# Rewriting an eight-core decoder-layer kernel: transposed activations, interleaved query chunks, paired key tiles

## The chip, the cores and the metric

The kernel runs on the eight cores of one Trainium2 chip. All cores run the same program on their own data: core 2b + r computes half r of the tokens of batch element b. The metric is the device time in microseconds of the slowest core. In the profile PE is TensorE (PEld its weight loads), DVE is VectorE, ACT is ScalarE, POOL is GpSimd and SP is the engine that issues most transfers.

## The reference, cut to what matters

One decoder layer over x of 4 x 4096 x 2048 (float32). In short:

```
h = rms_norm(x, g1);  q, k, v, p = split(h @ w_in)          # 1024 columns each, 8 heads of 128
q, k = rms_norm per head
gate[s, n] = q[s] . mean(k of block n)                        # blocks of 256 keys
sel = top 3 of the past blocks;  keys used = sel blocks + own block (causal)
a = softmax(q k^T / sqrt(128) + rel_bias[bucket(distance)]) v
m = (mean over the last 2/4/8/16 tokens of p, minus p) @ pool_w * pool_scale
x = x + concat(a, m) @ w_out
u = rms_norm(x, g2) @ w_up                                    # 2 x 5632 columns
y = conv_b + conv_w[0] u[t-2] + conv_w[1] u[t-1] + conv_w[2] u[t]
x = x + (silu(y_gate) * y_val) @ w_down
```

## The kernel before

A small scheduler (`Sched.op`, line 82 on) appends instructions to each engine in program order and emits a semaphore wait for every tile that an instruction reads or overwrites; each engine works strictly in the order written. Between the four stages a `barrier` makes every engine wait for everything. All transfers are issued at line 114, by SP or, when they convert float32 to bfloat16, by POOL.

Each core is given 4096 tokens: its own 2048 and the 2048 before them (zeros for r = 0). It computes 2048 + 128 output tokens; the 128 extra ones (a "halo") are needed because the convolution looks back two tokens.

Stage 1 (lines 258 to 505) normalizes x in tiles of 128 tokens (`rmsnorm_tile`, L246 to L254), transposes each tile on TensorE (L330) and evicts it to `hnT` (L334, L339). Four groups of 1024 tokens then pass over eight slabs of `w_in`, 512 columns each: q and k as 128 x 512 matmuls (L382) with a per-head norm (L386, L395 to L403), v and p at L432. The w_in slabs are loaded again for each group. Pooling (L466 to L491) goes tile by tile: matmuls with a band matrix, an eviction, matmuls with `pool_w`, an eviction. k, q, v and m go to DRAM.

Stage 2 (lines 507 to 728) is the attention. Per head, four chunks of 512 queries meet 20, 24, 28 and 32 key tiles of 128, and the halo of 128 queries meets 16. One unit is one key tile: scores into one PSUM bank (L645), a matmul with the identity that adds the bias when the tile is near (L650), a matmul that adds the selection mask (L652), Exp on ScalarE (L706), p times v with 128 x 512 moving data (L713), and the sum of the probabilities for the softmax denominator as a running sum on VectorE (L721). Scores run two units ahead. The next head is loaded by `load_head`; its gate uses L542 to L584.

Stage 3 (lines 730 to 800) multiplies with `w_out` (L763), adds x, normalizes, transposes back (L783) and writes `hn2T` to DRAM.

Stage 4 (lines 803 on) runs twice, for 1024 tokens each (`Gf`): 44 steps j, each with 64 matmuls of 128 x 512 for gate and value (L887), and in the first pass 32 matmuls of 2 columns for the two tokens before (L865). ScalarE copies the result out (L892, L895), VectorE does the convolution (L901, L905, L908) and the product (L914). Then `w_down` (L950): 32 groups of 44 matmuls, an eviction (L960), four float32 transposes (L964) and the residual (L968).

The order inside a step of stage 2 is the part that the change reorders most:

```
if n + 2 < NU:
    scores(n + 2)
...
sch.op(ACT, lambda: nc.scalar.activation(
    out=PT[pk][:, 0:W], in_=ps[sbk][:, 0:W], func=AF.Exp, bias=bcol, scale=1.0),
    rd=["ps%d" % sbk, "bias31", "zcol"], wr=["PT%d" % pk])
...
sch.ops(PE, fns, rd=["PT%d" % pk] + ["vh%d_%d" % (i, a) for a in range(4)], wr=[c["pOk"]])
```

## Time and profile before

| | us |
|---|---|
| median of 3 runs | 4157.92 |
| lowest, highest | 4153.73, 4164.92 |
| span of the profiled execution (slowest core) | 4163.6 |
| spans of its eight cores | 4131.8 to 4163.6 |

The profiled execution's own time is its span on the slowest core, core 2, whose trace is read below. It is 5.7 us above the median of the runs. A span runs from a core's first to its last instruction. A mean duration of a matmul includes the time that it spends in the pipeline, so matmuls overlap in the trace; the pace is read from the distance between starts or from a run of many.

### The profile page before, as it was taken

To read this page: it belongs to the slowest core of one execution; us is meant where nothing else is said; L and a number is where in the kernel's file an instruction comes from. 1 tells how busy PE (TensorE), PEld (TensorE's weight loads), DVE (VectorE), ACT (ScalarE), POOL (GpSimd) and SP (SyncE) were. 2 spreads that over 40 slices of the span, in tenths; PEclk is the share of its full clock that TensorE was granted. 3 is DMA by queue.
4 is the path that set the end of the run, shared out by engine and by line. 5 is a ranking of instruction groups with operands and counts; after the bars stand their busy time and mean duration, and the time that the engine had idled before them with its cause. 6 is when DMAs were issued, how large, how long until landed. Compare 5 with 4: busy or idle time off the path is not lost.

```text
span 4163.6 us, 58743 instructions; the slowest of 8 cores (4131.8 to 4163.6 us)
## 1 busy us (share of the span) xinstructions
PE 3717.5 (89%) x19528; PEld 1742.4 (42%) x19528; DVE 2004.2 (48%) x3117; ACT 1433.4 (34%) x2354; POOL 518.9 (12%) x588
## 2 busy tenths in 40 slices
PE   4988998994788888887978999999997999999999
PEld 2433444442333333333433444444443444444444
DVE  3322222122688888882325777773001677776000
ACT  4442533403577777782221222221000222221000
POOL 1111100001000000000001111111221111111221
PEclk9999998997899999999988999999998999999999
DMA  8687755555511111105558777778896787878887
GB/s 201 142 153 144 144 107 81 95 89 87 94 41 40 41 41 41 41 1 193 154 145 103 73 72 72 72 72 96 110 154 111 67 80 72 81 73 94 114 113 114
DMA packets 760856, 397.21 MB, mean 95 GB/s; under 512 B 640496, under 2 KB 732144, under 8 KB 750832
## 3 DMA queue, kind: packets, MB, share of 16 engines
q0 software_dynamic: 634656, 292.24, 53.5%
q1 hardware_dynamic: 125904, 101.22, 8.5%
q8 instruction: 162, 2.65, 0.3%
q14 instruction: 134, 1.10, 0.1%
HBM read 541.94 MB, written 69.99 MB: 147 GB/s over the span
## 4 chain that ended last, share of the span: by engine, by line
PE 74%; DVE 8%; DMA 6%; ACT 6%; issue 4%; SPq 0%; POOL 0%; DVEq 0%; ACTq 0%; POOLq 0%
PE ps L887 28%; PE ps L950 14%; PE ps L382 9%; PE ps L432 8%; PE ps L763 6%; DVE sb_accP L721 6%; ACT sb_PT L706 3%; PE ps L713 2%; DMA sb_wub<-w_up 2%; PE ps L652 2%; PE ps L645 2%; DMA sb_vh<-v_s 1%; ACT sb_mst L491 1%; DMA sb_wdb<-w_down 1%; PE ps L865 1%
## 5 line engine op out<-in xcount | busy, mean ns | idle before, releaser
L887 PE MATMUL ps<-sb_hn2T,sb_wub 128*128 128x512 bf16 x5632 | 1232.2, 381 | 37.0 <-DMA sb_hn2T<-hn2T_s 26.2
L887 PEld LDWEIGHTS ps<-sb_hn2T,sb_wub 128*128 128x128 bf16 x5632 | 548.8, 98 | 699.4 <-issue 52.9
L950 PE MATMUL ps<-sb_gT,sb_wdb 128*128 128x512 bf16 x2816 | 621.6, 381 | 11.3 <-DVE sb_halo_st L921 5.0
L721 DVE TENSOR_TENSOR sb_accP<-sb_accP,sb_PT 128x512 f32<-128x512 f32 x800 | 553.2, 692 | 140.6 <-ACT sb_PT L706 74.0
L950 PEld LDWEIGHTS ps<-sb_gT,sb_wdb 128*128 128x128 bf16 x2816 | 276.2, 98 | 333.7 <-issue 17.7
L713 PE MATMUL ps<-sb_PT,sb_vh 128*128 128x512 bf16 x960 | 333.5, 364 | 89.2 <-ACT sb_PT L706 55.4
L382 PE MATMUL ps<-sb_hnT,sb_wsl 128*128 128x512 bf16 x1664 | 382.3, 385 | 2.5 <-issue 1.7
L432 PE MATMUL ps<-sb_wsl,sb_hnT 128*128 128x512 bf16 x1600 | 352.7, 383 | 7.6 <-DMA sb_wsl<-w_in 6.7
L645 PE MATMUL ps<-sb_qTh,sb_kTh 128*128 128x512 bf16 x960 | 342.7, 365 | 0.6 <-ACT sb_MT L584 0.6
L652 PE MATMUL ps<-sb_MT,sb_esel 128*128 128x512 bf16 x960 | 342.6, 365 | 0.0
L114 POOL DMA_DIRECT2D sb_wub<-w_up x176 | 203.3, 1160 | 1101.6 <-PE ps L887 1052.9
L706 ACT ACTIVATE sb_PT<-ps,sb_bias 128x512 bf16<-128x512 f32 x496 | 320.4, 682 | 52.3 <-PE ps L652 39.1
L968 DVE TENSOR_TENSOR sb_obuf<-ps,sb_x1g 128x512 f32<-128x512 f32 x64 | 44.2, 691 | 602.3 <-PE ps L964 492.7
L892 ACT ACTIVATE sb_ugb<-ps 128x512 f32<-128x512 f32 x176 | 105.3, 598 | 527.9 <-PE ps L887 527.9
L706 ACT ACTIVATE sb_PT<-ps,sb_zcol 128x512 bf16<-128x512 f32 x368 | 248.5, 685 | 101.1 <-DVE sb_accP L721 53.4
L895 ACT ACTIVATE sb_uvb<-ps 128x512 f32<-128x512 f32 x176 | 105.4, 599 | 502.5 <-PE ps L887 502.5
L382 PEld LDWEIGHTS ps<-sb_hnT,sb_wsl 128*128 128x128 bf16 x1664 | 163.8, 99 | 204.4 <-issue 16.8
L960 ACT ACTIVATE sb_yT<-ps 128x512 f32<-128x512 f32 x64 | 38.2, 597 | 610.4 <-PE ps L950 585.3
L432 PEld LDWEIGHTS ps<-sb_wsl,sb_hnT 128*128 128x128 bf16 x1600 | 157.0, 99 | 198.8 <-issue 15.9
L901 DVE TENSOR_SCALAR sb_yvb<-sb_uvb,sb_cw,sb_cb 128x512 f32<-128x512 f32 x176 | 147.5, 838 | 183.1 <-ACT sb_uvb L895 183.1
L713 PEld LDWEIGHTS ps<-sb_PT,sb_vh 128*128 128x128 bf16 x960 | 92.3, 99 | 260.7 <-issue 203.5
L114 POOL DMA_DIRECT2D sb_wdb<-w_down x128 | 135.8, 1075 | 490.0 <-PE ps L964 435.5
(110 smaller groups left out, 3410.6 us busy)
## 6 DMA issues: line engine op xcount, KB each, us to landing
sb_wub<-w_up POOLq DMA_DIRECT2D x176, 512.0 KB, 9.1
sb_wsl<-w_in POOLq DMA_DIRECT2D x112, 512.0 KB, 13.0
sb_wdb<-w_down POOLq DMA_DIRECT2D x128, 352.0 KB, 9.2
sb_xbuf<-xs POOLq DMA_DIRECT2D x24, 1024.0 KB, 12.5
sb_xo<-xs POOLq DMA_DIRECT2D x17, 1024.0 KB, 9.1
x_s<-sb_x1t SPq DMA_DIRECT2D x17, 1024.0 KB, 5.3
sb_x1g<-x_s POOLq DMA_DIRECT2D x8, 2048.0 KB, 19.0
out<-sb_obuf SPq DMA_DIRECT2D x8, 2048.0 KB, 16.0
```

The source lines that it names most:

```text
L114: q.h.dma_start(out=out, in_=in_).then_inc(sem, 16)
L382: fns = [lambda dc=dc: nc.tensor.matmul(ps[pa][:], W[:, dc, hh * 128:(hh + 1) * 128], hnT[:, dc, c * 512:(c + 1) * 512], start=(dc == 0), ...
L432: fns = [lambda dc=dc, ti=ti, pv=pv: nc.tensor.matmul(ps[pv][:], hnT[:, dc, ti * 128:(ti + 1) * 128], W[:, dc, :], start=(dc == 0), stop=( ...
L645: fns.append(lambda kt=kt, cs=cs: nc.tensor.matmul(ps[sbk][:, cs], kTh[i][:, kt * 128:(kt + 1) * 128], qTh[i][:, q0:q0 + nq], start=True, ...
L652: fns.append(lambda kt=kt, cs=cs: nc.tensor.matmul(ps[sbk][:, cs], esel[:, kt // 2, :], MT[i][:, q0:q0 + nq], start=False, stop=True))
L706: sch.op(ACT, lambda: nc.scalar.activation(out=PT[pk][:, 0:W], in_=ps[sbk][:, 0:W], func=AF.Exp, bias=bcol, scale=1.0), rd=["ps%d" % sbk, ...
L713: fns.append(lambda idx=idx, kt=kt: nc.tensor.matmul(c["pOap"][:, 0:nq], vh[i][:, kt, :], PT[pk][:, idx * nq:(idx + 1) * nq], start=(kt == ...
L721: sch.op(DVE, lambda: nc.vector.tensor_tensor(out=c["acc"][:, 0:W], in0=c["acc"][:, 0:W], in1=PT[pk][:, 0:W], op=ALU.add), rd=["PT%d" % pk ...
L763: fns.append(lambda cc=cc, src=src: nc.tensor.matmul(ps[bank][:], src[:, cc % 8, qi * 128:(qi + 1) * 128], wo_sb[:, cc, sl * 512:(sl + 1) ...
L887: fns = [lambda gv=gv, dc=dc, pbank=pbank, c=c, wi=wi: nc.tensor.matmul(ps[pbank][:], wub[wi][:, gv, dc, :], hn2T[:, dc, c * 512:(c + 1) * ...
L901: sch.op(DVE, lambda u=u, y=y, jj=jj, lo=lo: nc.vector.tensor_scalar(out=y[:], in0=u[:, lo:lo + 512], scalar1=cw[:, 2, jj:jj + 1], scalar2 ...
L950: fns = [lambda j=j: nc.tensor.matmul(ps[pa][:], wdb[wi][:, j, :], gT[:, j, c * 512:(c + 1) * 512], start=(j == 0), stop=(j == NJ - 1)) fo ...
```

## The change

The arithmetic of the reference stays; nearly every line is new. The host now hands over x transposed (`xT`, features on partitions), a copy of x for the residual (`xres`), all weights rearranged so that each transfer reads long rows, and takes a transposed output. Barriers are gone; tiles are placed by hand in one SBUF area and a tile waits for whatever used its bytes before.

- Tokens. A core takes every second chunk of 512 queries (4 of 8), each with the two tokens before it: 4 segments of 514 columns instead of 2176 tokens. The four chunks of a head meet 8, 16, 24 and 32 key tiles; the last four of each are trimmed to the causal part. The 8 halo queries of a head are done together (`halo_s`, `halo_o`), with 28 + 28 matmuls of 8 columns.
- Stage 1. `prep` scales x by g1 into a resident `hnT` of all 4096 tokens and sums squares on ScalarE and VectorE; there is no transpose. The factor 1/rms is applied to v and p when they are evicted; for q and k it goes into their own norm (an addition to the squares). Each w_in slab is loaded once: k and v of the first four heads in 8 groups while x arrives, then q in pieces of 257 columns, k, v, q, and p with pooling per 512 tokens (`pool_mix`: 3 + 3 band matmuls per 128 channels into two banks, evictions of 258 and 256 columns, then `pool_w` in 16 matmuls of 257 columns).
- Attention. A unit is two key tiles in two PSUM banks with one Exp over up to 1024 columns; two such pairs alternate (`sp`), and scores run one unit ahead. The probabilities are the stationary operand and v, with a column of ones appended, the moving one (129 columns), so that the denominator comes out of the matmul; the running sum on VectorE is gone. Results take turns in three PSUM banks (`ob`), are divided (`fin_half`) and transposed (`fin_tr`). The bias table of a head is loaded as float32 (`bst`) and converted on VectorE (`load_b`).
- Output and MLP. The output projection works on `mix` with w_out stationary, six pieces of 342 or 343 columns per 128 features, keeps `hn2` resident and sums squares. The up projection uses three pieces per 1028 columns; 1/rms is multiplied in by VectorE during eviction; the centre tap of the convolution moves to ScalarE; convolution instructions are 1024 wide, with one buffer each for gate and value. The down projection has no transposes.

The diff, cut to its core (indentation reduced):

```diff
-        fns.append(lambda kt=kt, cs=cs: nc.tensor.matmul(
-            ps[sbk][:, cs], kTh[i][:, kt * 128:(kt + 1) * 128], qTh[i][:, q0:q0 + nq],
-            start=True, stop=False))
-        if near:
-            j = (D0 + 384) // 128
-            fns.append(lambda j=j, cs=cs: nc.tensor.matmul(
-                ps[sbk][:, cs], ident_b[:], bTh[i][:, j, 0:nq], start=False, stop=False))
-        fns.append(lambda kt=kt, cs=cs: nc.tensor.matmul(
-            ps[sbk][:, cs], esel[:, kt // 2, :], MT[i][:, q0:q0 + nq], start=False, stop=True))
...
-    if u["kts"][0] == 0:
-        sch.op(DVE, lambda: nc.vector.tensor_copy(out=c["acc"][:, 0:W], in_=PT[pk][:, 0:W]),
-               rd=["PT%d" % pk], wr=[c["acck"]])
-    else:
-        sch.op(DVE, lambda: nc.vector.tensor_tensor(
-            out=c["acc"][:, 0:W], in0=c["acc"][:, 0:W], in1=PT[pk][:, 0:W], op=ALU.add),
-            rd=["PT%d" % pk, c["acck"]], wr=[c["acck"]])
...
-            if Gf == 0:
-                fns = []
-                for gv in range(2):
-                    for dc in range(16):
-                        fns.append(lambda gv=gv, dc=dc, wi=wi: nc.tensor.matmul(
-                            ps[7][:, gv * 2:gv * 2 + 2], wub[wi][:, gv, dc, :], hn2Th[:, dc, :],
-                            start=(dc == 0), stop=(dc == 15)))
...
-            fns = [lambda k=k: nc.tensor.transpose(
-                ps[pt][:, k * 128:(k + 1) * 128], yT[e2][:, k * 128:(k + 1) * 128], ident_f[:])
...
+def prep(g, dc):
+    n = xuse[0]
+    i = n % NX
+    xuse[0] += 1
+    a = g % 2
+    c0 = g * 512
+    sch.op(DVE, lambda: nc.vector.tensor_scalar(
+        out=hnT[:, dc, c0:c0 + 512], in0=xp[i][:], scalar1=g1[:, dc:dc + 1], scalar2=None, op0=ALU.mult),
+        rd=["xp%d" % i, "g1_t"], wr=["hnT/%d/%d" % (g, dc)])
+    if dc == 0:
+        sch.op(ACT, lambda: nc.scalar.activation(out=acc[a][:], in_=xp[i][:], func=AF.Square),
+               rd=["xp%d" % i], wr=["acc%d" % a])
+    else:
+        j = dc % 2
+        sch.op(ACT, lambda: nc.scalar.activation(out=sqx[j][:], in_=xp[i][:], func=AF.Square),
+               rd=["xp%d" % i], wr=["sqx%d" % j])
+        sch.op(DVE, lambda: nc.vector.tensor_tensor(out=acc[a][:], in0=acc[a][:], in1=sqx[j][:], op=ALU.add),
+               rd=["sqx%d" % j, "acc%d" % a], wr=["acc%d" % a])
...
+    stats_a(g)
+    for u in range(8):
+        if u == 1:
+            stats_b(g)
+        if u < 4:
+            job_qk(2, u, g, g * 512, 512, k_s, g * 512, gqk[:, 1:2])
+        else:
+            job_v(4, 4 * g + u - 4)
+        if g + 1 < 8:
+            prep(g + 1, 2 * u)
+            prep(g + 1, 2 * u + 1)
+        flush(1 if u < 4 else 0)
+        if g == 7 and u == 3:
+            load_slab(0)
...
+    fa = [mm(3, 0, 17, ptail[:, cs], bandT[:, c, g, :], True, False),
+          mm(3, 2, 143, P[:, 0, cs], bd[:, g, :], False, False),
+          mm(3, 130, 128, P[:, 1, cs], bandA[:, g, 0:128], False, True)]
+    fb = [mm(4, 0, 15, P[:, 1, cs], bandA[:, g, 128:143], True, False),
+          mm(4, 0, 143, P[:, 2, cs], bandA[:, g, :], False, False),
+          mm(4, 128, 128, P[:, 3, cs], bandA[:, g, 0:128], False, True)]
+    rk = ["ptail", "pt%d" % q2, "bandA_t", "bandT_t", bdk]
+    sch.ops(PE, fa, rd=rk, wr=["ps3"])
+    sch.op(DVE, lambda: nc.vector.tensor_copy(out=mxd[:, c4, 0:258], in_=bank(3, 0, 258)),
+           rd=["ps3"], wr=["mxd/%d" % c4])
...
+    sch.dma(SP, kTh[i][:], k_s[h], rd=[("qk", 1, h, g * 512) for g in range(8)], wr=["kTh%d" % i])
...
+def load_b(h):
+    i = h % 2
+    sch.dma(SP, bst[:], btab_d[h], wr=["bst"])
+    sch.op(DVE, lambda: nc.vector.tensor_scalar(out=bTh[i][:], in0=bst[:], scalar1=b31[:, h:h + 1],
+                                                scalar2=None, op0=ALU.subtract),
+           rd=["bst", "b31_t"], wr=["bTh%d" % i])
...
+    for n in range(4 * c + 4):
+        if n < 4 * c + 2:
+            parts = [(2 * n, 0, 0), (2 * n + 1, 512, 0)]
+        elif n == 4 * c + 2:
+            parts = [(2 * n, 0, 0), (2 * n + 1, 512, 128)]
         else:
+            parts = [(2 * n, 0, 256), (2 * n + 1, 256, 384)]
...
+    sch.op(ACT, lambda: nc.scalar.activation(out=PT[p3][:, 0:w], in_=psp[sp][:, 0:w], func=AF.Exp,
+                                             bias=zcol[:], scale=1.0),
+           rd=["ps%d" % (2 * sp), "ps%d" % (2 * sp + 1), "zcol"], wr=["PT%d" % p3])
+    for half in range(2):
         fns = []
+        b = ob(h, c, half)
+        for (kt, o, qs) in u["parts"]:
+            for qt in (2 * half, 2 * half + 1):
+                if qt * 128 < qs:
+                    continue
+                x0 = o + qt * 128 - qs
+                oo = (qt % 2) * 129
+                fns.append(lambda kt=kt, x0=x0, oo=oo, b=b, st=(kt == 0 and qt % 2 == 0),
+                           sp_=(kt == 8 * c + 4 + qt): nc.tensor.matmul(
+                    bank(b, oo, oo + 129), PT[p3][:, x0:x0 + 128], vh[i][:, kt, :], start=st, stop=sp_,
+                    skip_group_check=True))
...
+    return OB[(2 * (4 * h + c) + half) % 3]
...
+    if k == 2 and h + 1 < NH:
+        load_kq(h + 1)
+        load_v(h + 1)
+        load_b(h + 1)
+    if ui + 1 < NU:
+        scores(ui + 1)
+    pv(ui)
+    if u["n"] == 4 * c + 2:
+        fin_half(h, c, 0)
+    if u["n"] == 4 * c + 3:
+        fin_half(h, c, 1)
+        after(ui + 2, lambda h=h, c=c: fin_tr(h, c))
...
+    b = n % 8
+    fns = [lambda cc=cc: nc.tensor.matmul(bank(b, 0, w), wo[m % 3][:, cc, :], mix[gi][:, cc, o:o + w],
+                                          start=(cc == 0), stop=(cc == 15)) for cc in range(16)]
+    sch.ops(PE, fns, rd=["wo%d" % (m % 3)] + mixk[gi], wr=["ps%d" % b])
+    out_post(n, m, gi, o, w, b)
...
+    for (o, w) in PIECES:
+        b = fbank()
+        bs.append(b)
+        fns = [lambda dc=dc: nc.tensor.matmul(bank(b, 0, w), wub[i][:, gv, dc, :],
+                                              hn2[gf][:, dc, o:o + w], start=(dc == 0), stop=(dc == 15))
+               for dc in range(16)]
...
+    for (o, w), b in zip(PIECES, bs):
+        sch.op(DVE, lambda: nc.vector.tensor_tensor(
+            out=uf[:, o:o + w], in0=bank(b, 0, w), in1=s2[:, gf * GC + o:gf * GC + o + w], op=ALU.mult),
+            rd=["ps%d" % b, "s2/%d_%d" % (gf, o)], wr=[uk])
+    sch.op(ACT, lambda: nc.scalar.activation(
+        out=y[:], in_=u[:, :, 2:514], func=AF.Identity, bias=cb[:, jj:jj + 1],
+        scale=cw[:, 2, jj:jj + 1]), rd=[uk, "cw_t", "cb_t"], wr=[yk])
+    for tap in (1, 0):
+        sch.op(DVE, lambda: nc.vector.scalar_tensor_tensor(
+            out=y[:], in0=u[:, :, tap:tap + 512], scalar=cw[:, tap, jj:jj + 1], in1=y[:],
+            op0=ALU.mult, op1=ALU.add), rd=[uk, "cw_t", yk], wr=[yk])
+    if gv == 0:
+        sch.op(ACT, lambda: nc.scalar.activation(out=y[:], in_=y[:], func=AF.Silu), rd=[yk], wr=[yk])
+sch.op(DVE, lambda: nc.vector.tensor_tensor(
+    out=gT[:, j, :], in0=yg[:].rearrange("p c w -> p (c w)"), in1=yv[:].rearrange("p c w -> p (c w)"),
+    op=ALU.mult), rd=["y0_%d" % gf, "y1_%d" % gf], wr=["gT/%d" % j])
```

## Rows read from the trace of the kernel before

**Rows 1.** The page: busy time, share of the span and instructions of each engine.

```profile
PE 3717.5 (89%) x19528; PEld 1742.4 (42%) x19528; DVE 2004.2 (48%) x3117; ACT 1433.4 (34%) x2354; POOL 518.9 (12%) x588
```

**Rows 2.** Windows: stretches of core 2, busy time, granted clock, DMA share, GB/s.

```profile
core 2: us, PE busy (x) PEld busy (x) DVE busy (x) ACT busy (x) POOL busy (x), PEclk, DMA share, GB/s
0.00:79.00 79.00, 18.30 (x128) 11.21 (x128) 25.80 (x28) 30.33 (x49) 7.98 (x16) 1.00 0.84 216
79.00:966.00 887.00, 808.12 (x4098) 381.39 (x4096) 237.82 (x301) 320.87 (x538) 91.11 (x128) 0.96 0.62 116
966.00:1060.00 94.00, 24.84 (x241) 17.87 (x242) 21.49 (x41) 30.00 (x65) 20.14 (x38) 0.61 0.77 134
1060.00:1875.00 815.00, 707.15 (x3592) 315.13 (x3590) 663.05 (x1102) 627.98 (x976) 36.00 (x66) 0.97 0.19 39
1875.00:2206.00 331.00, 259.27 (x1394) 124.19 (x1395) 85.76 (x87) 82.87 (x136) 19.18 (x28) 0.91 0.60 170
2206.00:2856.00 650.00, 645.01 (x4193) 310.48 (x4192) 471.57 (x792) 152.17 (x265) 101.06 (x88) 0.99 0.74 72
```

**Rows 3.** The chain that ended last: start, length, what.

```profile
847.13 110.68 PE ps L432 x512
...
2887.44 9.50 PE ps L950 x44
2897.37 9.50 PE ps L950 x44
...
3202.91 16.55 PE ps L887 x64
```

**Rows 4.** Timeline of attention: two of eleven consecutive 128-column matmuls, start and duration.

```profile
1181.75 0.22 PE L645 MATMUL ps<-sb_qTh,sb_kTh 128*128 128x128 bf16 x1
...
1182.31 0.22 PE L650 MATMUL ps<-sb_bTh,sb_ident_b 128*128 128x128 bf16 x1
```

**Rows 5.** Timeline of attention: from scores to Exp, from Exp to the next matmul.

```profile
1060.60 0.63 PE L652 MATMUL ps<-sb_MT,sb_esel 128*128 128x512 bf16 x1
...
1061.33 0.69 ACT L706 ACTIVATE sb_PT<-ps,sb_bias 128x512 bf16<-128x512 f32 x1 [34.03 <-PE ps L652]
...
1305.32 1.49 ACT L706 ACTIVATE sb_PT<-ps,sb_zcol 128x512 bf16<-128x512 f32 x2 [2.27 <-DVE sb_accP L721]
...
1306.15 0.38 PE L713 MATMUL ps<-sb_PT,sb_vh 128*128 128x512 bf16 x1 [1.41 <-ACT sb_PT L706]
```

**Rows 6.** Groups by line and shape: count, busy us, mean ns of one.

```profile
L721 DVE TENSOR_TENSOR sb_accP<-sb_accP,sb_PT 128x512 f32<-128x512 f32 x800 | 553.2, 692 | 140.6 <-ACT sb_PT L706 74.0 <-DVE sb_accP L721 4.1 <-DVE sb_accP L718 0.5
...
L706 ACT ACTIVATE sb_PT<-ps,sb_zcol 128x512 bf16<-128x512 f32 x368 | 248.5, 685 | 101.1 <-DVE sb_accP L721 53.4 <-ACT sb_PT L706 20.2 <-PE ps L652 12.9
...
L905 DVE SCALAR_TENSOR_TENSOR sb_ygb<-sb_ugb,sb_cw,sb_ygb 128x512 f32<-128x512 f32 x176 | 132.3, 752 | 19.0 <-DVE sb_ygb L901 0.9
...
L901 DVE TENSOR_SCALAR sb_ygb<-sb_ugb,sb_cw,sb_cb 128x512 f32<-128x512 f32 x176 | 97.0, 551 | 86.6 <-ACT sb_ugb L892 80.4 <-DVE sb_uvb L872 0.4
...
L491 ACT ACTIVATE sb_mst<-ps,sb_zcol,sb_pscale 128x128 bf16<-128x128 f32 x136 | 61.6, 457 | 172.9 <-PE ps L484 160.8 <-DMA mT_s<-sb_mst 0.8
...
L671 ACT ACTIVATE sb_rec<-sb_lnd,sb_zcol 128x512 f32<-128x512 f32 x32 | 23.1, 721 | 4.0 <-ACT sb_lnd L668 0.7
...
L671 ACT ACTIVATE sb_rec<-sb_lnd,sb_zcol 128x128 f32<-128x128 f32 x8 | 3.2, 401 | 0.7
...
L674 DVE TENSOR_TENSOR sb_aT<-ps,sb_rec 128x128 bf16<-128x128 f32 x8 | 2.3, 292 | 5.0 <-ACT sb_rec L671 5.0
```

**Rows 7.** DMA issues: KB each (of the destination), median us to landing.

```profile
sb_wub<-w_up POOLq DMA_DIRECT2D x176, 512.0 KB, 9.1
...
sb_kTh<-kT_s SPq DMA_DIRECT2D x8, 1024.0 KB, 5.3
```

**Rows 8.** Timeline between stages 1 and 2: first load, first Exp.

```profile
1000.20 0.33 SPq L114 DMA_DIRECT2D sb_kTh<-kT_s  x1
...
1024.91 0.69 ACT L706 ACTIVATE sb_PT<-ps,sb_bias 128x512 bf16<-128x512 f32 x1 [1.25 <-PE ps L652]
```

More of the change, by code:

```diff
@@ L64, in _deps @@
     def _deps(self, q, rd, wr):
+        for b in rd:
+            self._begin(b)
+        for b in wr:
+            self._begin(b)
         for b in rd:
```

1579 lines of the change are left out of this document (797 added, 782 removed).

## Prediction

> **What bounds the kernel now.** I read the page's totals first: TensorE is busy 89% of the span, VectorE 48%, ScalarE 34% [rows 1]. Then windows by stage, to see where the other 11% lies [rows 2]. The up projection is solid TensorE work at full clock. Lost time sits in four places: the first 79 us, in which TensorE only transposes; the 94 us between stages 1 and 2, in which it works 25 us; attention, where it is busy 707 of 815 us with VectorE at 663; and stage 3 with its entry into the MLP, 259 of 331. Third, the chain of waits, for the pace of a solid stretch: 110.68/512 gives 216.2 ns per 512-column matmul, at the 2.4 GHz level [rows 3]. Eleven 128-column ones in a row start 56 ns apart, though the weights change each time [rows 4]. So the pace is 1.3 ns + 0.42 ns a column: 145.3 ns for 343 columns, 109.2 for 257, 55.5 for 129. TensorE bounds, so I price the change as TensorE time per stage, and check at each stage whether VectorE, ScalarE or a transfer takes over.
>
> Other prices [rows 6]. VectorE, one of two inputs float32: 159 ns + 1.04 ns a column (692 at 512, 292 at 128), so 516 at 343; the fused multiply-add 752 at 512, so 1284 at 1024; 0.11 us of idle time ahead of each that follows another (19.0/176). ScalarE: 0.83 ns a column (721 against 401), so an Exp of 1024 is 685 + 427 = 1112, and an Identity with a scale and a bias read per partition 457 at 128, so 1200 at 1024.
>
> **Stage 1, before 966 us.** Removed: the transposes, the q and p of a whole 128-token halo tile, three of four passes of w_in loads. Kept: k and v, 64 jobs each of 16 matmuls (3.46 us). First phase, 8 groups of 4 k jobs (3.46 + 0.22 for the norm's matmul) and 4 v jobs: 28.6 us a group, 229. VectorE in a group: 16 scalings at 0.55, 15 sums at 0.69, four times at most 1.44 for the k norm, 0.7 for statistics: 25.6 us, so hidden, but if it costs 20% more the phase is VectorE's; ends 229 and 246. Lead-in: 4 MB of x and 4 MB of w_in must land; at the first window's 216 GB/s [rows 2] (float32 counted as read 8 MB, as written 6) that is 28 to 37 us, less the jobs done on the way: 30 (ends 20 and 45) in place of 79. Then q: 64 x (16 x 109.2 + 109 ns) = 119; k: 32 x 3.68 = 118; v: 32 x 3.46 = 111; p: 34 x 3.46 = 118. Each `pool_mix` makes TensorE wait: about 1.1 us for the last eviction of p, four rounds of about 1.0 (band matmuls 0.14, pipeline and signal 0.27, eviction of 258 columns 0.43, signal 0.14), then 16 matmuls behind ScalarE evictions of 0.56, about 3; 8.5 us, and about 2.5 lost to the lower clock after it (a pause took the clock to a mean of 0.61 between the stages [rows 2], and after another one 64 matmuls took 16.55 us against 13.84 [rows 3]): 8 x 11 = 88 (ends 50 and 115). Small waits (a slab, the tail tile's bytes) 10. Stage 1: 30 + 229 + 119 + 118 + 111 + 118 + 88 + 10 = 823.
>
> **Into attention.** Before, 24.7 us pass from the first load to the first Exp [rows 8]; the rest of the 94 is pooling at the end and a later wait for v, which is now one long-row load. SP issues the load of k behind the last store of m, so the chain stays exposed. VectorE must now convert the bias table before the gate, and the table is fourth in SP's queue: +8. 33 (ends 25 and 50). Attention starts at 856 instead of about 1025.
>
> **Attention.** Per head, scores and their bias and mask parts fall to 90,112 columns (191 matmuls, 38.1 us); p times v is 296 matmuls of 129 columns (16.4); halo, gate and transposes about 5. That is 59.5 us of TensorE against 864 units of three to four 512-column matmuls before. VectorE's 800 sums of 692 ns go. ScalarE: 32 Exp of 1112, 4 of 1002, 4 of 575, about 45 us with the rest: no bound. The new limit is the alternation: PV(n) waits for Exp(n), and scores run only one unit ahead. From the last score matmul's pace to Exp takes 0.17 (duration 0.38 against 0.216) + 0.10, from Exp to PV 0.15 [rows 3, 5]. Two units cannot take less than PV 0.44 + scores 0.86 + 0.27 + 1.11 + 0.15 = 2.83 us, 1.41 each against 1.31 of TensorE; that binds in 18 far units a head, while a near one (1.74 of TensorE) hides it. Sum per head: 18 x 1.41 + 3 x 1.53 + 11 x 1.74 + 4 x 1.40 + 4 x 0.74 + 5 = 62.5 us; 8 heads 500 (ends 476, all hidden, and 530).
>
> The next head's loads are new on the path. SP can issue k, q, v and the table only when head h - 1 is finished, 3.6 MB behind each other; one MB of k lands in 5.3 us [rows 7], so the table lands after about 13 us. Its conversion stands in VectorE's order ahead of `fin_half` of chunk 0, and that frees the PSUM bank which chunk 1 needs for its second half, about 7 us into the head. TensorE, PV first and all behind it, then waits about 8 us, and 2 more at the lower clock; 6 heads (the first two loads meet free buffers): 60 (ends 0, if four transfers overlap fully, and 100). Attention: 560, ending at 1416. Before it ended at 1875.
>
> For p times v the Trainium skill (TensorE: Matmul & The Clock Gate, section Back-to-back issue gap) speaks against this change: in a stream of weight load and matmul it gives about 81 ns for 128 columns. By it 2,368 matmuls would cost 60 us more. The trace disagrees: such pairs run at 55 ns [rows 4].
>
> **Output projection.** 1,536 matmuls of 343: 223 us, plus 2; VectorE (two of 0.52 per 2.3 us piece) and ScalarE hide. There is no entry wait, since `hn2` never leaves the chip: 331 becomes 225, to 1641.
>
> **MLP.** Up: per j 96 x 145.3 = 13.95 us against 64 x 216.2 = 13.84 + halo; 88 of them 1228. VectorE in one j, strictly in order with single buffers: twice [3 x 516 of eviction, gaps, wait of 1.2 + 0.2 for ScalarE's centre tap, 2 x 1284] + 1.23; with 0.1 a gap 13.2 us. Only 5% of cover: at gaps of 0.2 it is 14.3. I take it as hidden (ends 0 and +85). Weights: 2 MB a step landed in 9.1 us [rows 7] under 13.95; rows are now longer, so hidden. Down: 64 x 9.50 = 608 [rows 3]; the 0.43 between groups, the transposes, goes. Two handovers from up to down at 6.3 us (the last eviction, tap, sums, product) + 2.5 of clock: 18. End 8. MLP: 1862; before, from 2206 to the end, 1958.
>
> **Sum.** 823 + 33 + 560 + 225 + 1862 = 3503, and about 7 of clock recovery elsewhere: 3510, against the profiled 4163.6. That execution is 5.7 us above the median, within what I can resolve. A difference under 0.3% (12 us) cannot be told from no change here.
>
> **Rivals.**
> - VectorE bounds the up projection. For: 13.2 of 13.95, a chain with a wait on ScalarE in it; against: gaps of 0.11 are what VectorE shows now [rows 6]. At 14.9 us a step: 88 x 0.95 = +84, 3595. Chance 0.15.
> - Attention is slower than counted: loads late by 15 instead of 8, or far units at 1.6; +42 and +28: 3580. Chance 0.10. If p times v were paced by its weight loads, 89 ns each on average (1742.4/19528 [rows 1]), it would cost 2,368 x 33.5 ns = 79 more, 3590; chance 0.03, since the loads hide in [rows 4]. The Trainium skill's rule above is of this kind.
> - Head loads land early and pooling overlaps: -60 and -35: 3415. Chance 0.09.
> - Slower than before: TensorE, denser now on all cores, is granted a lower mean clock. Its work is about 3,250 us at full clock; the total passes 4163 when the mean falls under 3250/3903 = 0.83, a third of the time at 1.2 GHz. Against: [rows 2] show 0.99 in 650 us of unbroken work, the 2.4 GHz level; the low figures stand where TensorE had paused. At 0.81 it gives 4270. Chance 0.03. The Trainium skill (same page, section The HAM clock gate) says that dense work on three cores of a die brings a 13/16 clock. By that rule this rival would hold; the trace, with eight cores in solid work, does not show it.
> - The forecast, TensorE-bound everywhere but in the waits named: 0.60, with a range of its own of 3440 to 3570.
>
> Faster holds in all but the clock rival and a remainder: 0.96; same 0.01; slower 0.03. The range runs from 3410 (head loads and pooling hidden) to 3690 (VectorE's bound, late loads and the upper ends of stage 1 together).
>
> **What would show it.** The first k matmul near 12 us, attention's first Exp near 856; no L330-like transposes; far units 1.4 us apart; in heads 2 to 7 a pause near the fifth unit, released by VectorE's `fin_half` behind the table; j steps of 13.95 us with TensorE unbroken. Steps above 14.2 us with VectorE full mean the first rival; no pause in the heads means that I mis-sized the loads. Wrong altogether: a clock under 0.9 in the up projection, or weight loads that land later than 14 us.

## The result

The changed kernel takes 3635.5 us (the middle of four, 3625.2 to 3637.7) against 4157.9: a ratio of 0.873, 95% interval 0.870 to 0.876. Forecast were 3510, with a range of 3410 to 3690. So direction and range held, and the point was about 125 us too low. Executions in which the cores of a die ran at a lower granted clock (one of five of the changed kernel: 0.82 on cores 0 to 3, 4153 us) are left out of every time and ratio here, and the profiled one of run 12 was such a one. The profiled execution of the changed kernel took 3633.6, with a span of 3632.2 on core 1; the forecast's terms are set against this one.

The page's totals, which answer to [rows 1]:

```profile
span 3632.2 us, 57785 instructions; the slowest of 8 cores (3601.6 to 3632.2 us)
## 1 busy us (share of the span) xinstructions
PE 3360.0 (93%) x21710; PEld 1969.0 (54%) x21710; DVE 1387.2 (38%) x2246; ACT 1132.4 (31%) x1482; POOL 162.6 (4%) x305
```

TensorE's busy time fell by 357 us and its share rose from 89 to 93%: of the span 4163.6 - 3632.2 = 531 us went, more than of the work, so idle time went too. Where, the windows by stage say (columns as in [rows 2]):

```profile
0.00:50.00 50.00, 5.59 (x12) 1.30 (x12) 15.32 (x39) 10.79 (x17) 5.10 (x13) 1.00 0.91 182
50.00:277.00 227.00, 224.04 (x1047) 104.42 (x1048) 150.79 (x293) 142.33 (x250) 1.77 (x4) 1.00 0.68 162
...
590.00:673.00 83.00, 60.02 (x529) 52.32 (x527) 25.71 (x68) 41.08 (x98) 4.60 (x8) 0.90 0.46 82
673.00:870.00 197.00, 170.72 (x864) 80.94 (x864) 49.96 (x98) 34.08 (x61) 5.08 (x6) 0.87 0.12 25
870.00:914.00 44.00, 2.73 (x34) 2.06 (x33) 8.79 (x25) 3.22 (x5) 3.44 (x5) 0.50 0.92 269
914.00:1525.00 611.00, 513.49 (x4731) 308.62 (x4731) 120.70 (x374) 346.67 (x351) 0.00 (x0) 0.96 0.13 42
1525.00:1766.00 241.00, 226.98 (x1540) 150.60 (x1540) 87.75 (x180) 97.55 (x186) 8.99 (x17) 0.98 0.84 172
...
2699.60:3316.50 616.90, 616.07 (x4224) 411.49 (x4222) 404.96 (x482) 154.47 (x132) 46.52 (x88) 1.00 0.47 78
```

Against before, attention falls from 815 to 611 us (VectorE from 663 busy us to 121), the output projection from 331 to 241, all that stands ahead of attention from 1060 to 914, the MLP from 1958 to 1866. Those four are 204 + 90 + 146 + 92 = 532 us, the whole gain. What is left of idle time sits in attention (98 us), in the first 50 us (44), in the 44 us at 870 (41), in p and pooling from 673 to 870 (26) and in 590 to 673 (23). The list of TensorE's waits names them:

```profile
PE psp L430 <- DVE hnT L372: 47.3, 11, 27.3
PE psp L845 <- DVE rec L856: 43.2, 6, 8.0
PE psp L690 <- DVE qh L689: 41.9, 8, 36.2
PE psp L845 <- ACT PT L832: 41.9, 76, 1.3
PE psp L557 <- DVE hnt L611: 17.0, 1, 17.0
PE psp L1095 <- DVE gT L1068: 12.6, 2, 6.3
PE psp L574 <- DVE mxd L583: 10.1, 24, 0.7
PE psp L443 <- DVE sqb L437: 9.3, 3, 4.9
PE psp L574 <- DVE pt L560: 9.0, 8, 1.5
```

(us in all, times, longest.) From the top: the lead-in (k's matmuls for the scaled x), six pauses in attention, the gate before head 0, the alternation of p times v with Exp, the tail tile of p, the two hand-overs from up to down, the pooling's evictions, q's norm, and the pooling's wait for the last eviction of p.

The second line is the pause that the forecast had described. Two answers of one stretch show it; first VectorE's timeline at the start of head 1 (start, length):

```profile
992.64 0.42 DVE L868 COPY mix<-psp 128x512 bf16<-128x512 bf16 x1 [2.85 <-PE psp L865]
1002.18 1.27 DVE L669 TENSOR_SCALAR bTh<-bst,b_t 128x2016 bf16<-128x2016 f32 x1 [9.12 <-DMA bst<-btab]
1003.37 0.17 DVE L856 RECIPROCAL rec<-psp 128x2 f32<-128x2 f32 x1
```

and then TensorE's:

```profile
1004.21 0.59 PE L845 MATMUL psp<-vh,PT 128*128 128x129 bf16 x4 [7.97 <-DVE rec L856]
1004.60 0.63 PE L799 MATMUL psp<-qTh,kTh 128*128 128x512 bf16 x1
1005.02 0.63 PE L808 MATMUL psp<-MT,esel_t 128*128 128x512 bf16 x1
...
1008.55 0.38 PE L808 MATMUL psp<-MT,esel_t 128*128 128x512 bf16 x1
1008.76 0.38 PE L799 MATMUL psp<-qTh,kTh 128*128 128x512 bf16 x1
```

VectorE stands at the table's conversion from 993 to 1002, because the load has not landed. The reciprocal behind it comes late, the PSUM bank stays taken, and TensorE stands for 8 us. Behind the pause the 512-column matmuls start 0.42 us apart until about 1008; then 0.21. The granted clock of the two stretches is 0.50, the 1.2 GHz level, and 1.00, the 2.4 GHz level:

```profile
1004.20:1008.00 3.80, 3.79 (x21) 2.40 (x22) 0.42 (x1) 0.92 (x1) 0.00 (x0) 0.50 0.00 0
1008.30:1012.00 3.70, 3.70 (x30) 2.19 (x29) 0.42 (x1) 1.63 (x2) 0.00 (x0) 1.00 0.00 0
```

Two far units, later in the same head:

```profile
1043.83 0.62 PE L845 MATMUL psp<-vh,PT 128*128 128x129 bf16 x8
1044.29 0.38 PE L799 MATMUL psp<-qTh,kTh 128*128 128x512 bf16 x1
...
1045.40 0.62 PE L845 MATMUL psp<-vh,PT 128*128 128x129 bf16 x8
...
1046.72 0.62 PE L845 MATMUL psp<-vh,PT 128*128 128x129 bf16 x8
```

From 1043.83 to 1046.72 are 2.89 us for two units, against 2.83 forecast, and eight matmuls of 129 columns with eight weight loads take 0.46, about 57 ns each ([rows 4] had 56 at 128). One row of the loads answers to [rows 7]: weights of the up projection land in 6.2 us now, not 9.1.

```profile
wub<-w_up POOLq DMA_DIRECT2D x176, 512.0 KB, 6.2
```

### The profile page after: what moved, and what is told of

Same layout as the page of the kernel before. It is cut to its first block, busy times and chain, and to the rows that moved or that the text cites. A ratio compares the mean times of both kernels' runs of the same rounds, so it can differ in the third digit from the quotient of the medians.

```text
span 3632.2 us, 57785 instructions; the slowest of 8 cores (3601.6 to 3632.2 us)
## 1 busy us (share of the span) xinstructions
PE 3360.0 (93%) x21710; PEld 1969.0 (54%) x21710; DVE 1387.2 (38%) x2246; ACT 1132.4 (31%) x1482; POOL 162.6 (4%) x305
## 4 chain that ended last, share of the span: by engine, by line
PE 80%; DMA 8%; ACT 4%; issue 3%; DVE 3%; SPq 0%; DVEq 0%; ACTq 0%; POOL 0%; POOLq 0%
PE psp L1043 34%; PE psp L1095 17%; PE psp L430 8%; PE psp L466 4%; PE psp L845 4%; PE psp L557 3%; PE psp L799 3%; PE psp L808 3%; DMA xr<-xres 3%; DMA bst<-btab 3%; ACT PT L832 2%; PE psp L803 1%; DMA xp<-xT 1%; DMA q_s<-stg 1%; DVE x1t L958 1%
## 5 line engine op out<-in xcount | busy, mean ns | idle before, releaser
L1043 PE MATMUL psp<-hn,wub 128*128 128x343 bf16 (+1 forms) x8448 | 1234.5, 309 | 7.7 <-ACT hn L963 7.7
L1043 PEld LDWEIGHTS psp<-hn,wub 128*128 128x128 bf16 x8448 | 824.2, 98 | 418.1 <-issue 8.4
L1095 PE MATMUL psp<-gT,wdb 128*128 128x512 bf16 x2816 | 611.8, 381 | 12.6 <-DVE gT L1068 12.6
L1063 DVE SCALAR_TENSOR_TENSOR y<-u,cw_t,y 128x1024 f32<-128x1024 f32 x352 | 452.1, 1284 | 281.7 <-ACT y L1059 263.2
L1095 PEld LDWEIGHTS psp<-gT,wdb 128*128 128x128 bf16 x2816 | 276.3, 98 | 347.8 <-issue 18.2
L430 PE MATMUL psp<-hnT,wsl 128*128 128x257 bf16 (+1 forms) x2048 | 364.0, 333 | 50.0 <-DVE hnT L372 47.3
L832 ACT ACTIVATE PT<-psp,zcol 128x1024 bf16<-128x1024 f32 (+1 forms) x320 | 329.2, 1048 | 219.3 <-PE psp L808 212.6
L1056 DVE TENSOR_TENSOR u<-psp,s 128x343 f32<-128x343 f32 x528 | 270.6, 513 | 129.9 <-PE psp L1043 100.6
L799 PE MATMUL psp<-qTh,kTh 128*128 128x512 bf16 (+3 forms) x640 | 234.5, 369 | 0.0
L984 PE MATMUL psp<-mix,wo 128*128 128x343 bf16 (+1 forms) x1536 | 226.8, 311 | 6.3 <-DVE x1t L958 6.2
```

Of the source, the lines that this page charges most:

```text
L430: fns = [lambda dc=dc: nc.tensor.matmul(bank(b, 0, w), W[:, dc, hh * 128:(hh + 1) * 128], hnT[:, dc, lo:lo + w], start=(dc == 0), stop=(dc ...
L799: fns.append(lambda kt=kt, o=o, qs=qs, w=w, last=not (near or masked): nc.tensor.matmul(psp[sp][:, o:o + w], kTh[i][:, kt * 128:(kt + 1) * ...
L832: sch.op(ACT, lambda: nc.scalar.activation(out=PT[p3][:, 0:w], in_=psp[sp][:, 0:w], func=AF.Exp, bias=zcol[:], scale=1.0), rd=["ps%d" % (2 ...
L984: fns = [lambda cc=cc: nc.tensor.matmul(bank(b, 0, w), wo[m % 3][:, cc, :], mix[gi][:, cc, o:o + w], start=(cc == 0), stop=(cc == 15)) for ...
L1043: fns = [lambda dc=dc: nc.tensor.matmul(bank(b, 0, w), wub[i][:, gv, dc, :], hn2[gf][:, dc, o:o + w], start=(dc == 0), stop=(dc == 15)) fo ...
L1056: sch.op(DVE, lambda: nc.vector.tensor_tensor(out=uf[:, o:o + w], in0=bank(b, 0, w), in1=s2[:, gf * GC + o:gf * GC + o + w], op=ALU.mult), ...
```

## The experiments

Twelve kernels ran. Runs 1 to 8 and 11 each alter one thing in the changed kernel (run 8 needs a second, named there). "Stage" is read in the trace, from the first to the last of the matmuls named, on the slowest core of each profiled execution. The eight cores don't agree in every stage, so the next column has the medians of all eight, changed kernel and run. The ratio is to the kernel before, with its interval.

| run | stage read | changed kernel | run | medians of eight cores | ratio [interval] |
|---|---|---|---|---|---|
| changed kernel | | | | | 0.873 [0.870, 0.876] |
| 1 table first | attention | 607.0 | 553.5 | 591.5, 553.1 | 0.861 [0.855, 0.868] |
| 2 p times v later | attention | 607.0 | 568.0 | 591.5, 556.7 | 0.864 [0.859, 0.868] |
| 3 twelve q buffers | start of p | 678.5 | 649.1 | 677.2, 649.8 | 0.864 [0.860, 0.869] |
| 4 pooling between tiles | p to first scores | 237.0 | 200.9 | 237.2, 199.1 | 0.864 [0.858, 0.869] |
| 5 eight x buffers | output projection | 232.7 | 224.5 | 231.2, 228.6 | 0.873, no interval |
| 6 VectorE loaded | MLP | 1866 | 1964 | 1867, 1965 | 0.896 [0.893, 0.898] |
| 7 head 0 early | last p tile to scores | 54.9 | 18.6 | 54.6, 18.6 | 0.868 [0.862, 0.875] |
| 8 no ones column | attention | 607.0 | 717.7 | 591.5, 713.9 | 0.905 [0.899, 0.911] |
| 9 runs 1 to 5 and 7 | attention | 607.0 | 510.8 | 591.5, 510.9 | 0.829 [0.828, 0.830] |
| 10 run 9, p times v twice | attention | 510.8 (run 9) | 617.7 | 510.9, 619.6 | 0.857 [0.855, 0.858] |
| 11 constant later | end of first k job | 52.2 | 52.9 | 52.0, 52.5 | 0.873 [0.870, 0.876] |
| 12 run 9, 11, x1 buffers | whole | | | | 0.827 [0.825, 0.829] |

**Run 1, the pauses.**

```diff
+                load_b(h + 1)
                 load_kq(h + 1)
                 load_v(h + 1)
-                load_b(h + 1)
```

> The bias table of the next head is loaded first of the four head loads, ahead of k, q and v. Theory: the six pauses of 7 to 8 us in heads 1 to 6 come from VectorE, which stands at the table's conversion behind the late table and so delays the reciprocal that frees a bank; the table's own buffer is free a head earlier, so the wait should go whole: TensorE's idle time released by the reciprocal falls from 43 us to under 5, heads last 71 to 72 us instead of 79, and with 1 to 2 us of clock after each pause the time falls by 45 to 60 us, to about 3585. Rival: the table is only one of four transfers of 3.6 MB, and k, q and v, now behind it, are as late for the gate at unit 20: the pause moves, and the time falls by less than 12 us.

Attention fell by 53.5 us between the slowest cores, and the waits for the reciprocal left the list. k, q and v, now behind the table, are waited for nowhere. In the window from head 1 to the end this is all that TensorE waits for:

```profile
PE psp L845 <- ACT PT L832: 36.3, 65, 1.3
PE psp L690 <- DVE qh L689: 5.0, 6, 0.8
```

The theory holds: on core 1 it was 43 us of pauses and 10 of low clock behind them (a granted clock of 0.96 in attention before, 0.99 in this run). The forecast had 60 for the same thing. Core 1 had it worst: on the other seven the same six pauses made 24 to 35 us, and the median of attention fell by 38. The pause follows the table's landing: 11.9 us after its issue in the median on core 1, 8.7 on core 5, where the pauses made 24.1. The whole time fell by 46 us, to 3589.6.

**Run 2, the alternation.**

```diff
         scores(0)
+        exp_u(0)
+        scores(1)
...
             if ui + 1 < NU:
-                scores(ui + 1)
+                exp_u(ui + 1)
+            if ui + 2 < NU:
+                scores(ui + 2)
             pv(ui)
```

> p times v of unit n is issued behind the scores of unit n + 2 instead of n + 1 (three p buffers are there already). Theory: the alternation of TensorE and ScalarE is the rest of the attention's idle time, 42 us before p times v in pairs and 1.1 to 1.3 us behind each copy of the mask rows; with the lag two far units need 2.62 us of TensorE and 2.4 us of the chain, so pairs go from 2.89 to about 2.65 and the time falls by 35 to 50 us, to about 3595; the six pauses stay. Rival: the far units are slow in TensorE itself (weight loads that don't hide, half-clock stretches): TensorE's waits for Exp go, its busy time rises instead, and the time falls by less than 12 us.

Attention fell by 39.0 us between the slowest cores, by 35 in the median. The first of TensorE's waits in this stretch:

```profile
PE psp L848 <- DVE rec L859: 43.7, 6, 7.8
PE psp L690 <- DVE qh L689: 8.4, 7, 1.5
PE psp L808 <- ACT PT L829: 7.3, 7, 1.1
PE psp L799 <- ACT PT L829: 3.3, 8, 0.4
```

Of 41.9 us behind Exp 10.6 are left, and the pauses stand as they did, so the two causes are separate. The gain is more than the far units' share of the forecast (18 x 0.10 a head, 14 us in all), since the halo and the mask copies also sit in the alternation: in the changed kernel's timeline 14 of the 76 waits behind Exp follow a copy of the mask rows and make 16.9 us, and 8 follow the halo's Exp and make 4.9; the other 54 make 20.2.

**Run 3, the stores of q.**

```diff
+        stq = [at("stq%d" % i, 167936 + 1024 * i, [128, 512], BF16) for i in range(12)]
...
+            so, sk = (stq[k % 12], "stq%d" % (k % 12)) if wide[0] else (stg[i3], "stg%d" % i3)
...
-                sch.dma(SP, dst[head, :, col:col + w], stg[i3][:, 0:w], rd=["stg%d" % i3],
+                sch.dma(SP, dst[head, :, col:col + w], so[:, 0:w], rd=[sk],
                         wr=[("qk", s // 2, head, col)])
```

> The normalized q (and the second half of k) go out through 12 buffers instead of 3. Theory: while a slab of w_in is loaded, a store of 257 columns takes 10 us and more to land, three buffers cover only 3 x 1.87 us, and TensorE stands behind VectorE: 34 us in the two q passes and up to 17 us before the tail tile of p. 12 buffers cover 22 us, so q jobs keep their 1.87 us: 35 to 50 us less, about 3595. Rival: it isn't the delay of a store but the rate of the queue beside the slab: the stores back up, 12 buffers fill as 3 did, and less than 15 us are won.

The first p tile comes 29.4 us earlier, a little under what was expected; the whole run is about 33 us shorter. In the changed kernel VectorE waited for these stores, between 277 and 685 us:

```profile
DVE stg L451 <- DMA q_s<-stg: 18.7, 5, 6.8
DVE hnt L611 <- DMA q_s<-stg: 14.1, 1, 14.1
```

In run 3 they are down to one wait of 0.8 us; TensorE's wait for the tail tile fell from 17.0 to 3.2 us and that for q's norm from 9.3 to 1.1. The stores are late where a slab is loaded beside them: of the loads and stores in run 3 from 270 to 660 us, two rows for the same store, the first four at the end of the first phase, while slab 0 comes in:

```profile
k_s<-stq SPq DMA_DIRECT2D x32, 128.0 KB, 1.9
k_s<-stg SPq DMA_DIRECT2D x4, 128.0 KB, 9.8
```

(KB each, median us to landing.) It was delay, not rate: buffers cured it.

**Run 4, pooling between the tiles of p.**

```diff
+                    if len(prev) == 2 and t == 0:
+                        pool_out(*prev.pop(0)[:2])
+                    if prev:
+                        pool_round(*prev[-1], t)
...
-                pool_mix(s, c)
+                prev.append((s, c, q2, s - 6))
```

> The pooling's band rounds of one chunk are issued between the p tiles of the next chunk, one round behind each tile, and its last matmuls a tile later. Theory: of the 9.6 us that each of eight poolings takes, TensorE works 2.8 (24 band matmuls of 574 columns in four rounds, 16 matmuls of 257), and the rest is the eviction chain between VectorE and TensorE; the tiles fill it, and 7 of 8 poolings fall to about 3 us: 45 to 55 us less, about 3585. Rival: VectorE, which must evict tile and round one behind the other, or the clock keeps the period: less than 15 us.

From the first to the last p tile 182.1 us became 139.8: the 33 tiles in it are 114.2 at 3.46, so the seven poolings in between cost 9.7 us each before and 3.7 now. After the last tile it is 6 us longer, as one more half of a pooling drains there. Together -36 (-38 in the median), less than the 45 to 55 expected, by that drain and by the 0.9 us above TensorE's work that each pooling keeps.

**Run 5, the residual x.**

```diff
-            sch.dma(SP, xr[n % 4][:, 0:w], xres[m, :, gi * GC + o:gi * GC + o + w], wr=["xr%d" % (n % 4)])
+            sch.dma(SP, xr[n % 8][:, 0:w], xres[m, :, gi * GC + o:gi * GC + o + w], wr=["xr%d" % (n % 8)])
...
-                    load_xr(n + 3)
+                    load_xr(n + 7)
```

> The residual x of the output projection is loaded seven pieces ahead into eight buffers, instead of three ahead into four. Theory: a piece takes 2.3 us and a load lands after 6.7 us in the median, so three ahead has no margin: VectorE waits 26.7 us for it, the eight banks give out, and the stage takes 241 us where TensorE needs 227; with seven ahead the waits go and the time falls by 10 to 14 us. Rival: the stage loses its time at its entry and its end (first banks, the hand-over to the up projection behind ScalarE), not to these loads: VectorE's waits fall, the time by less than 5 us.

The waits went, and a gain isn't shown. On the slowest core the stage's matmuls take 224.5 us, TensorE's work alone, against 232.7 on core 1 of the changed kernel. But cores 4 to 6 of the changed kernel take 225 to 226 without the edit, and four cores of run 5 take 231 to 232 with it; the medians are 3 us apart. In the whole time (3628.8 and 3631.9 us) nothing can be told from the spread of the runs either, as the rival had it. The hand-over to the MLP behind ScalarE stays, 8.8 us against 8.0. VectorE's 26.7 us of waits for these loads went, on every core, and waits for the stores of the sum came, 11.1 us here and 16 to 25 on the other cores:

```profile
DVE x1t L958 <- DMA x_s<-x1t: 11.1, 4, 5.2
```

**Run 6, VectorE's cover in the up projection.**

```diff
-                    for tap in (1, 0):
+                    for tap in ((1, 0) if gf == 0 and gv == 1 else (1, 0, 0)):
```

> One fused multiply-add of 1024 columns on VectorE is added per step of the up projection in the first half of the query columns (the gate part's tap 0 is added twice), and two per step in the second half (both parts' tap 0 twice); so the convolution isn't the reference's. Theory of the prediction: VectorE's chain of a step is 12.8 us (it waits 1.1 us a step for TensorE now) under TensorE's 14.0; one more operation of 1.28 + 0.11 us brings it to about 14.2, so the first half grows from 622 us by 5 to 15 us; two bring it to 15.6, so the second half grows from 617 us by 65 to 75 us: about +80 in all, 3715. Rival: the wait for TensorE isn't slack that can be filled (VectorE waits for ScalarE's centre tap for 3 us a step, and what is added there is hidden): less than 25 us in all.

The MLP grew by 98 us, the first half by 18 (628 to 646, of which 12 is the hand-over to down), the second by the rest. The cover is as thin as the forecast's first rival had it: one operation of 1.39 us in a step is almost covered, two aren't. The changed kernel's own wait of VectorE for TensorE tells the cover without an experiment; it is in its list of waits from 1766 to 3316 us:

```profile
DVE u L1056 <- PE psp L1043: 100.6, 87, 1.9
```

100.6 / 88 = 1.14 us a step. Under load the hand-overs grow too: TensorE's two waits for the product before down took 12.6 us and now take 39.8.

**Run 7, head 0 early.**

```diff
+        def early(step):
+            if step == 0:
+                load_kq(0)
+                sch.dma(SP, bst0[:], btab_d[0], wr=["bst0"])
+            elif step == 2:
+                sch.op(DVE, lambda: nc.vector.tensor_scalar(out=bTh[0][:], in0=bst0[:], scalar1=b31[:, 0:1],
+                                                            scalar2=None, op0=ALU.subtract),
+                       rd=["bst0", "b31_t"], wr=["bTh0"])
+                load_v(0)
+                gate_a(0)
...
+                if s == 7 and c < 3:
+                    early(c)
```

> Head 0's k, q and bias table are loaded while the second half of p is still computed (their place is free after the first half), the table through a buffer of its own, v behind its conversion; VectorE takes the block sums of k then too, and the masks of the gate are loaded ahead of the last pooling. Theory: of the 44 us between pooling and the first scores, some 30 are the loads in one queue behind the last store of m and the sums of k; the gate itself, with its transposes, remains: 12 to 18 us, so 25 to 32 us less, about 3608. Rival: the gate's own chain (VectorE's maxima, the copies of the mask rows, the clock after the pause) is most of the 44: less than 12 us.

From the last p tile to the first scores 18.6 us instead of 54.9: 36.3 less, more than expected, and 18.6 to 19.9 on every core. The masks' loads and the bias table's wait went too, which may be the rest of the gain; no run parts them. The gate's chain and the last pooling are what remains. The interval of the ratio overlaps that of the changed kernel, so this rests on the stage; the middle of the times is 3603.0 us.

**Run 8, the ones column undone.**

```diff
+                    sch.op(DVE, lambda: nc.vector.tensor_tensor(out=aout, in0=aout, in1=pin, op=ALU.add),
+                           rd=["PT%d" % p3, "accS%d" % a2], wr=["accS%d" % a2])
...
-                            bank(b, oo, oo + 129), PT[p3][:, x0:x0 + 128], vh[i][:, kt, :], start=st, stop=sp_,
+                            bank(b, oo, oo + 128), PT[p3][:, x0:x0 + 128], vh[i][:, kt, 0:128], start=st, stop=sp_,
...
+            fns = [lambda t=t: nc.tensor.matmul(bank(b, t * 129 + 128, t * 129 + 129),
+                                                accS[i2][:, 256 * half + 128 * t:256 * half + 128 * t + 128],
+                                                ones_f[:, 0:1], start=False, stop=True, skip_group_check=True)
+                   for t in range(2)]
```

> The ones column of v is not used: VectorE sums the p tiles over the key tiles (two additions of up to 512 columns a unit, as the kernel before did, in 4-byte numbers), and two one-column matmuls a half chunk make the denominators. Theory: VectorE is busy 16 of 79 us in a head; the sums add about 72 x 0.65 = 45 us, so it stays under TensorE, but its order now puts the reciprocals, the gate's work and the table's conversion behind sums: some 1 us more at each half chunk and in the gate, 20 to 60 us in all, 3655 to 3700. Rival A: hidden entirely, less than 12 us: then the ones column as such gave nothing, and the gain came from the smaller units. Rival B: VectorE's sums pace the units as before (2 x 0.69 + 0.2 = 1.6 us a far unit against 1.44): 100 us and more.

The run also takes each half chunk's reciprocal one unit later (not in the cut above), since the sums must be complete first; what that does alone no run shows. Rival B held: attention is 110.7 us longer, 122 in the median. Groups, the window and then waits of that stage, from 920 and from 990 us to its end:

```profile
L843 DVE TENSOR_TENSOR accS<-accS,PT 128x512 f32<-128x512 f32 (+3 forms) x602 | 391.3, 650 | 103.0 <-ACT PT L833 54.1 <-DVE accS L843 2.3 <-DVE mix L883 0.2
```

```profile
920.00:1636.00 716.00, 565.62 (x4958) 350.95 (x4957) 512.67 (x1003) 346.81 (x348) 0.00 (x0) 0.89 0.10 35
```

```profile
ACT PT L833 <- DVE accS L843: 104.2, 53, 10.4
...
PE psp L866 <- DVE accS L843: 66.1, 28, 8.7
```

VectorE is busy 513 of 716 us, 391 of them with the sums, and yet sets the pace: Exp waits for a p buffer until VectorE has summed it, and the one-column matmuls wait for the last sum. Part of the cost shows in TensorE: its busy time in the stage rose from 513 to 566 us, at a granted clock of 0.89 against 0.96. Undone alone, the ones column is worth 111 us in the changed kernel, more than half of the 204 that attention won, and it is paid with one more column in 128 on TensorE. What the larger units and the fewer columns are worth by themselves no run took apart, and the gains of the other three stages are read from the windows alone.

**Runs 9 and 10, all six edits, and p times v twice.**

> The six edits that each took time off are put together: the table first, p times v one unit later, 12 buffers for q, pooling between the p tiles, eight buffers for the residual, head 0 loaded early. Theory: the waits are separate, so the stage times add: attention 607 less 53 less 39 = 515 us, close to its TensorE work of about 510; p and the way into attention 237 less 36 less 36 = 165; q and the tail tile 28 less; output projection 8 less. In all about 200 us: 3435, with 3420 to 3460. Rival: some of them cover the same time (the pause at the table and the alternation both fall on p times v; pooling's end and the early head both lie before the first scores): 3480 to 3530.

Run 9 took 3443 us, a ratio of 0.829: better than both kernels. The stages add, up to some 8 us: attention 510.8 (515 expected), TensorE 96% busy. The 8 us expected of the output projection are missing: with its hand-over it takes 242 us again on core 1 and 231 to 240 on the others, against 234 to 246 in the changed kernel. VectorE now waits for the stores of x1, which still have four buffers:

```profile
DVE x1t L994 <- DMA x_s<-x1t: 30.0, 14, 5.1
```

Run 10 differs from it by `for rr in range(2):` around the matmul of p times v, started in the first pass only.

> On top of all six edits every matmul of p times v is issued twice into the same sums; numerator and denominator double together, so the output stays the reference's. It prices the 2,368 matmuls of 128 by 129 that load new weights each time, in a stage where TensorE has little left to wait for. Theory of the prediction: 55.5 ns each, so the attention grows by 131 us, less the little idle time that the second pass fills: 115 to 135. Rival: weight loads pace them, by 81 to 89 ns each: 192 us and more.

Attention grew by 106.9 us, 45 ns for each of 2,368 matmuls, far from 192 (108.7 in the median). In the timeline 16 of them start within 0.91 us, 57 ns apart. 45 instead of 57 means that the second pass filled time that had been idle; the windows show 7 us of that (21.5 to 14.8), the other 20 I can't place, though gaps shorter than the modelled end of a matmul count as busy.

**Run 11, the constant in front.** VectorE's first waiting instruction is the product that makes `gqs`; the run issues it before `q_slab(0)` instead of in `load_consts`.

> On the changed kernel alone, one operation is moved: VectorE's product of a 128 x 1 constant (the q gain by the head scale, line 319) is issued ahead of the first q job instead of ahead of the first scaling of x. Theory: it stands first in VectorE's order and waits until 24.1 us for a load of 1 KB that is issued behind five x tiles and beside two slabs, though the first x tile is there at 7.6; the x buffers come free only then, so the next x tiles are late too (10.2 us more). Without it the first k matmul comes at 10 to 14 us instead of 27.3, the first job is through at 36 to 42 us instead of 52, and the time falls by 10 to 16 us, to about 3624. Rival: the lead-in is a matter of bytes: 4 MB of x and two slabs at 160 to 190 GB/s are not there before 45 us, so the first matmul moves, but the first job's end doesn't: less than 4 us.

My theory fell. TensorE's timeline of this run:

```profile
20.77 1.86 PE L427 MATMUL psp<-hnT,wsl 128*128 128x512 bf16 x4 [20.77 <-DVE hnT L369]
42.29 1.87 PE L427 MATMUL psp<-hnT,wsl 128*128 128x512 bf16 x4 [19.66 <-DVE hnT L369]
46.28 1.86 PE L427 MATMUL psp<-hnT,wsl 128*128 128x512 bf16 x4 [2.13 <-DVE hnT L369]
51.20 1.86 PE L427 MATMUL psp<-hnT,wsl 128*128 128x512 bf16 x4 [3.06 <-DVE hnT L369]
```

The first four matmuls moved from 27.3 to 20.8, but the second four wait for the next x tiles until 42.3 (42.1 before), and the whole is the same. The sixth x tile is issued at 13.9 us now, 11 us earlier, and is scaled at 39.2. The transfer engines are 95% busy in the first 30 us of the run, and 94% in the changed kernel; the run's line:

```profile
0.00:30.00 30.00, 1.86 (x4) 0.43 (x4) 5.64 (x17) 4.43 (x6) 5.30 (x13) 1.00 0.95 163
```

Two slabs, of which only one is needed before 67 us, are loaded beside x, and the slowest of their eight pieces lands 30.9 us after its issue. That the second slab is what delays x fits this, but a run with the slab held back was not made.

**Run 12, the best version.** `x1t[n % 8]` instead of four, and run 11's move, on top of run 9.

> The six edits together, with the constant moved, and with eight buffers instead of four for the new residual x1 on its way out (in the run with the six edits VectorE waited 30.0 us for those stores, so that the output projection kept its 242 us). Theory: 10 to 16 us from the lead-in and 8 to 12 from the output projection: 3446 becomes 3418 to 3428. Rival: the stores are limited by rate, not by their number, beside the weight loads of that stage, and the lead-in by bytes: 3438 or more.

It took 3431 to 3441 us, 3437.9 in the middle, a ratio of 0.827: 5 us below run 9, with intervals that overlap, so neither edit is shown to give anything here. The 18 to 28 us expected did not come. Run 11 had shown nothing for the move; what four buffers for x1 cost stays open.

## Why the prediction was right, and where it was off

| step | forecast | measured |
|---|---|---|
| stage 1 | 823 | 870 |
| into attention | 33 | 44 |
| attention | 560 | 611 |
| output projection | 225 | 241 |
| MLP | 1862 | 1866 |

The five differences are 129 us; 7 of clock recovery were in the forecast besides, so 122 remain between 3510 and the span. All five point the same way, and the range of 280 us held their sum.

**MLP: right.** A step of the up projection took 616.07/44 = 14.0 us against 13.95. VectorE's operations came as priced (multiply-add 1284, eviction 513 against 516), its chain at 12.9 against 13.2, and run 6 shows how little cover there is. The match of the stage, 4 us, is in part luck: the two passes of up took 1239 us against 1228, and down with its hand-overs 627 against 634, where the two waits were 6.3 us each, as forecast.

**Attention: mechanism right, head under-sized.** The six pauses and their releaser were right; with the clock they were worth 53.5 us in run 1 on the slowest core against 60. That their size fits (about 8 forecast, 8.0 the longest) is luck of the core that was read: on the others the six make 24 to 35 us, 4 to 6 each, and the term of 60 was 22 too large for the median core. The failed step is the sum per head, 62.5: without pauses a head takes 553.5/8 = 69.2. I had priced the alternation only in far units. Run 2 shows 39.0/8 = 4.9 us a head for it against 1.8, and most of the difference lies where the halo and the mask rows' copies on ScalarE (1.01 us each) stand between two Exps: "about 5" was TensorE's work there, not the time of the chain. The rest of the difference is TensorE's own: with both causes gone a head is 63.9 us against 59.5 of counted work.

**p times v: right.** About 57 ns in the timeline, and run 10 excludes 81. Had weight loads paced it, run 10 would have grown by 192 or more.

**Stage 1: three terms mis-sized.** Lead-in: 30 forecast. The first phase ends at 290.4, and eight groups of 29.85 are 238.8, so it was 51.6; the first k matmul came at 27.3, not near 12. I counted the bytes of x and of one slab at 216 GB/s; both slabs and x share the engines, which moved 182 GB/s in the first 50 us, and the matmuls wait for x, 45.0 us in the first group. Run 11 shows that the order of VectorE's first instructions isn't the cause; that the second slab is stays untested. First phase: 29.85 a group against 28.6, as the statistics' eight one-column matmuls (0.8 us) and a wait of 0.27 per group were left out: +10. q to the tail tile: 348 + 10 of small waits forecast, 383 measured; run 3 takes 29 of it away, so the failed step is "small waits 10", where I did not ask how long a store takes beside a slab's load. Pooling went the other way: 9.7 us each against 11 (p and pooling 197 against 206).

**Into attention: right mechanism, too short.** 33 forecast, 44 measured; head 0's first load is issued at 873.3, right behind the last store of m, as the forecast had it, and the first Exp starts 45.0 us later, against 24.7 in [rows 8]. Head 0's bias table took 23.5 us to land and head 1's, loaded with it, about 17, where the six others took 11.0 to 12.5; and VectorE's conversion stands before the gate. Run 7 shows that all but 18.6 of the 54.9 us between the last tile and the scores could be hidden.

**Output projection.** 225 forecast, 241 measured on core 1. The failed step is "no entry wait": the MLP still waits for ScalarE's last scaling, 8.0 us here and 8.5 in the median, and that I had left out. The rest, 8 us on core 1, I had put at nothing with the loads of x and the stores of x1. VectorE waited 26.7 us for x there; but with these waits gone (run 5) the median fell by 3 us only, so what the rest is stays open.

**The rival on the other side** did not hold in the executions counted here: in the up projection the granted clock is 1.00, the 2.4 GHz level, in 617 us of unbroken work; the profiled execution's mean clock is 0.97, and 0.50 to 0.96 stand where TensorE had paused.
